# The order of PSUM reads and weight splits in a hybrid decoder layer: forget-gate, far-key and value units

## The chip, the cores and the metric

The kernel runs on the 8 cores of one Trainium2 chip. Each core computes 64 of the 512 tokens of one decoder layer, without talking to the others. The metric is the device time of the slowest core in microseconds (us), as the median over runs.

## The reference

```python
h = rms_norm(x, pre_mix_norm[l]);  proj = h @ w_in[l]
attn_cols, hg_cols, gate_cols = jnp.split(proj, split_at, axis=-1)
y_attn = attention_branch(attn_cols, rel_bias)      # 3 dilated groups, softmax merged over groups
y_hgrn = hgrn2_branch(hg_cols, lbs[l], hgrn_norm[l])# q, f, i, output gate; gated linear recurrence
merged = gates[:, :, 0] * (y_attn @ w_branch_attn[l]) + gates[:, :, 1] * (y_hgrn @ w_branch_hgrn[l])
x = x + rms_norm(merged @ w_out[l], post_mix_norm[l])
h = rms_norm(x, pre_ffn_norm[l])
x = x + rms_norm(conv_ffn(h, w_up[l], conv_w[l], conv_b[l], w_down[l]), post_ffn_norm[l])
```

In `hgrn2_branch` the forget gate is f = lb + (1 - lb) * sigmoid(...), and its products over the past weigh the recurrence. x has shape (1, 512, 1024), all in float32; d_ff is 2816.

## The kernel before

**Units.** All weights are one stream of 75 units of 128 x 2048 float32 (1 MB each), in the order of the table `UNITS`. SP loads them into slots of SBUF: a load waits until the unit that last used its slot is done on TensorE (PE), and until the load three places ahead has landed. The names say what a unit holds: F forget gate, I the recurrence's values, G merge gates, HQ the recurrence's queries, OG its output gate, K1, K2, K0 keys of the attention groups (K1 and K2 the far ones, dilated by 4 and 16; K0 the near one), Q1, Q2, Q0 their queries, V0 the near values, BH, BA, WO projections, U and D the ConvFFN.

**Split units.** F, I, K1, K2, K0 and V0 are needed for all past tokens and are multiplied in three passes: high times high, low times high, high times low. For each such unit ScalarE (ACT) writes `w_hi` from `raw` (`high_part`, L543) and VectorE (DVE) then writes `w_lo = raw - w_hi` (`low_part`, L661). PE's matmuls of these units stand at L940 to L942; units for the core's own queries run on plain weights (L1118). `SPLIT_AT` tells in front of which unit's other work on ACT and DVE the split of a later unit stands; each engine works strictly in this written order.

**PSUM.** PE fills banks 0 to 3 at the start, then 0 to 2 in a ring. A fill waits until the bank's last fill is read (`fill_read`). F,0 leaves its two halves in banks 0 and 1, F,1 in banks 2 and 3. I,0's first half goes to bank 0, G,0 and G,1 to bank 1, I,0's second half to bank 2; HQ,0 and HQ,1 follow G,1 in bank 1. PE's order is I,0 first half, G,0, I,0 second half, G,1, I,1 first half, HQ,0. The first half of K2,1 is in bank 1, and Q2,0 and Q2,1 fill that bank next.

**Around the change.** After the sum of squares of x, PE spreads the norm's factor over all partitions (`broadcast_rstd`), and DVE copies it from PSUM as `rstd_b`; every read of a projection multiplies by it. DVE reads F as `HF` (L756), ACT takes its tanh (L590), and `forget(h)` (L712 to L720) makes the gate products of head h; behind those of F,0 stand the bias lines (L776, L777), behind those of F,1 L781 to L785 and then G,1's read (L794). Later, DVE reads K2,1 (L761) and OG (`sl`, L725), and the recurrence's output is normed: ACT squares it (`o_sq`, L622), PE sums (L1272), DVE, GpSimd and DVE again make `rs_diag` (L830), and PE spreads it (L1276) ahead of K0,0. The score reads (`S`, L740) add the bias table.

**Behind the split units.** V0,1 is the last split unit. The load of WO,0 waits until V0,1 is done on PE (L456 below); 37 of the 75 loads come from there on.

Of the kernel before, what the change touches and what calls it, by code (L numbers as in the profile page):

```python
# [25 lines left out]
ALU = mybir.AluOpType  # L26
# [9 lines left out]
Q0 = SEQ - QN  # L36
KC = DM // P
HEADS, HD = 8, 64
HH = 4
# [36 lines left out]
AT = {u: n for n, u in enumerate(UNITS)}  # L76
# [8 lines left out]
def parts_of(n):  # L85

    name, i = UNITS[n]
    return 2 if name in PAST and name != "V0" else 1
# [10 lines left out]
def done(n, i=None):  # L99

    return PLACE[n, parts_of(n) - 1 if i is None else i] + 1
# [30 lines left out]
def bank_of(n, i=0):  # L132

    return BANKS[FILLS.index((n, i))]
# [35 lines left out]
def split_count(n):  # L170

    return sum(not plain(m) for m in range(n + 1))


def slot_plan(base, extra, once, skip=None):
    slots, before, uses = [], [], []
    ring, last, count = list(range(base)), {}, {}
    for n in range(N_UNITS):
# [5 lines left out]
        if n not in once:  # L184
# [11 lines left out]


SPLIT_AT = {0: ("I", 0), 1: ("I", 1), AT["I", 1]: ("K1", 0), AT["K1", 0]: ("K1", 1), AT["K1", 1]: ("K2", 0), AT["K2", 0]: ("K2", 1),
            AT["K2", 1]: ("K0", 0), AT["Q0", 0]: ("K0", 1), AT["Q0", 1]: ("V0", 0), AT["BH", 0]: ("V0", 1)}
SPLIT_AT = {n: AT[u] for n, u in SPLIT_AT.items()}  # L200


# [35 lines left out]
def build(nc, A):  # L238
    ctx = ExitStack()
    with ctx:  # L240
# [4 lines left out]
        def place(name, shape, dt=F32, at=None):  # L245
            size = int(np.prod(shape[1:])) * (1 if dt == U8 else 4)
            if at is None:
                at = top[0]
                top[0] = at + (size + 31) // 32 * 32
                assert top[0] <= limit, (name, top[0])  # L250
            return nc.alloc_sbuf_tensor_at(name, shape, dt, offset=at)
# [7 lines left out]
        def sem(name):  # L259
            return ctx.enter_context(nc.semaphore(name))  # L260
# [24 lines left out]
        HF = place("HF", [P, HH, SEQ], F32, hg_at)  # L285
# [20 lines left out]
        K0 = place("K0", [P, HH, NEAR], F32, near_at)  # L306
        V0 = place("V0", [P, 2, 512], F32, near_at + HH * NEAR * 4)
# [14 lines left out]
        rstd_b = place("rstd_b", [P, SEQ])  # L322
# [34 lines left out]
        def c(name):  # L357
            at, w = CON[name]
            return con[:, at:at + w]
# [3 lines left out]
        ps = ctx.enter_context(nc.psum_tensor("ps", [P, 8, 512], F32))  # L363
# [16 lines left out]
        def bc(ap, n):  # L380

            return ap.unsqueeze(1).to_broadcast([P, n, ap.shape[1]])

        def along(ap, t):

            return ap.unsqueeze(2).to_broadcast([P, ap.shape[1], t])
# [16 lines left out]
        hi_done, lo_done, unit_done = sem("hi_done"), sem("lo_done"), sem("unit_done")  # L403
        fill_read = {"act": sem("fill_read_act"), "dve": sem("fill_read_dve")}
# [20 lines left out]
        def teller(eng, step):  # L425

            told = {}

            def tell(ins, s):
                ins.then_inc(s, 1)  # L430
                told[id(s)] = told.get(id(s), 0) + 1
                eng.wait_ge(s, told[id(s)])

            return (lambda ins: tell(ins, step)), tell
# [5 lines left out]
        def residues(ap):  # L440
            return ap.rearrange("p (u r) -> p r u", r=RES)
# [208 lines left out]
        def _(dve):  # L650
            run, tell = teller(dve, dve_step)
# [7 lines left out]
            def low_part(n):  # L659
                dve.wait_ge(hi_done, split_count(n))  # L660
                tell(dve.tensor_tensor(w_lo[SLOT[n]][:, :], raw[SLOT[n]][:, :], w_hi[HI[n]][:, :].bitcast(F32), ALU.subtract), lo_done)  # L661
# [40 lines left out]
            dve.wait_ge(rstd_ready, 1)  # L702
            tell(dve.tensor_tensor(diag[:, :, :], bc(ident, 4), along(rt[:, 0:4], P), ALU.mult), diag_ready)
            run(dve.tensor_copy(causal[:, :], c("causal")))
            dve.wait_ge(bcast_done, 1)
            tell(dve.tensor_copy(rstd_b[:, :], ps[:, 4, :]), rstd_b_ready)
            run(dve.tensor_scalar(half_b[:, :], rstd_b[:, Q0:], 0.5, None, ALU.mult))
# [35 lines left out]

            for n in range(N_UNITS):
                name, i = UNITS[n]
                if n in SPLIT_AT:
                    low_part(SPLIT_AT[n])
                fill = per_query(bank_of(n), 4) if (n, 0) in FILLS else None
                if n == AT["K1", 0]:
                    dve.wait_ge(xq_ready, 1)  # L750
                if name in ("F", "K1", "K2", "K0"):
                    for j in range(2):
                        b = bank_of(n, j)
                        dve.wait_ge(unit_done, done(n, j))
                        if name == "F":
                            tell(dve.tensor_tensor(HF[:, 2 * i + j, :], ps[:, b, :], rstd_b[:, :], ALU.mult), fill_read["dve"])  # L756
                        elif name == "K0":
                            tell(dve.tensor_tensor(K0[:, 2 * i + j, :], ps[:, b, 0:NEAR], rstd_b[:, NEAR0:], ALU.mult),
                                 fill_read["dve"])
                        else:  # L760
                            tell(dve.tensor_tensor(K12[int(name[1]) - 1][:, 2 * i + j, :, :], residues(ps[:, b, :]),  # L761
                                                   residues(rstd_b[:, :]), ALU.mult), fill_read["dve"])
# [142 lines left out]
                if n in GELU_AFTER:  # L905
# [4 lines left out]
                    for j in range(2):  # L910
                        b = 4 * u + 2 + j
# [24 lines left out]
        def _(pe):  # L936
# [109 lines left out]
            def values_unit(n, name, i):  # L1046

                steps = [m for m, (value, half, _) in enumerate(VALUE_STEPS) if (value, half) == (name, i)]

                def weigh_tokens(m):  # L1050
# [133 lines left out]
            def recurrence_out():  # L1184
                pe.wait_ge(states_ready, 2)
                pe.wait_ge(intra_ready, 1)
                for h in range(HH):
                    pe.matmul(per_query(6, HH)[:, h, :], HV[:, 3, P * h:P * (h + 1)], intra[:, h, :], start=True, stop=False,
                              skip_group_check=True)
                    for i, (qs, _) in enumerate(chunk_queries):  # L1190
                        ins = pe.matmul(per_query(6, HH)[:, h, qs], st[:, i, h, :], qE[:, h, qs], start=False, stop=True,
                                        skip_group_check=True)
                ins.then_inc(o_done, 1)
# [211 lines left out]
```

## Time and profile before

| | before |
|---|---|
| median of 3 runs | 361.97 us (361.58 to 362.51) |
| profiled execution | 362.2 us |
| span of its slowest core (4), first to last instruction | 360.0 us |
| spans of cores 0 to 7 | 354.0, 355.4, 350.5, 357.4, 360.0, 354.9, 353.5, 357.4 us |
| PE, DVE, ACT busy in core 4 | 321.1, 162.8, 77.2 us |
| moved by DMA in core 4 | 86.73 MB |

The profiled execution is 2.2 us longer than the span of its slowest core; the rest lies ahead of the first and behind the last instruction. PE's busy time counts matmuls that overlap and run at either of its clock's levels, 1.2 and 2.4 GHz.

### The profile page before, as it was taken

To read this page: it belongs to the slowest core of one execution; us is meant where nothing else is said; L and a number is where in the kernel's file an instruction comes from. 1 tells how busy PE (TensorE), PEld (TensorE's weight loads), DVE (VectorE), ACT (ScalarE), POOL (GpSimd) and SP (SyncE) were. 2 spreads that over 40 slices of the span, in tenths; PEclk is the share of its full clock that TensorE was granted. 3 is DMA by queue.
4 is the path that set the end of the run, shared out by engine and by line. 5 is a ranking of instruction groups with operands and counts; after the bars stand their busy time and mean duration, and the time that the engine had idled before them with its cause. 6 is when DMAs were issued, how large, how long until landed. Compare 5 with 4: busy or idle time off the path is not lost.

```text
span 360.0 us, 10100 instructions; the slowest of 8 cores (350.5 to 360.0 us)
## 1 busy us (share of the span) xinstructions
PE 321.1 (89%) x4560; PEld 273.0 (76%) x4560; DVE 162.8 (45%) x297; ACT 77.2 (21%) x126; POOL 16.5 (5%) x29
## 2 busy tenths in 40 slices
PE   6999869998999999978949999999469899999892
PEld 2678769997888888867849798998457788877650
DVE  4493999230324337017292853233123363345362
ACT  4762312061220110022202372231000120001010
POOL 0011022500000000001000000001000000000000
PEclk9999898999999999998999999999996999999998
DMA  7999500999560726489899919999999999999101
GB/s 198 286 308 344 215 4 18 276 227 300 208 233 2 243 110 181 170 254 300 280 300 330 354 76 315 316 333 343 304 350 339 334 347 340 322 326 371 49 2 29
DMA packets 14122, 86.73 MB, mean 241 GB/s; under 512 B 1808, under 2 KB 1936, under 8 KB 4608
## 3 DMA queue, kind: packets, MB, share of 16 engines
q1 hardware_dynamic: 13088, 83.59, 70.1%
q0 software_dynamic: 848, 2.40, 3.4%
q8 instruction: 36, 0.59, 0.7%
q10 hardware_dynamic: 144, 0.11, 0.1%
q14 instruction: 6, 0.05, 0.0%
HBM read 85.80 MB, written 0.28 MB: 239 GB/s over the span
## 4 chain that ended last, share of the span: by engine, by line
PE 60%; issue 25%; DVE 10%; ACT 2%; DMA 2%; POOL 0%; POOLq 0%; DVEq 0%; ACTq 0%
PE ps L1118 14%; PE ps L940 10%; PE ps L942 10%; PE ps L941 9%; PE ps L1060 5%; DVE w_lo L661 3%; PE ps L1069 3%; PE ps L1003 2%; DMA raw<-in_stream 2%; PE ps L1168 1%; PE ps L1232 1%; ACT w_hi L543 1%; DVE S L740 1%; DVE mx L742 1%; PE ps L1113 1%
## 5 line engine op out<-in xcount | busy, mean ns | idle before, releaser
L940 PE MATMUL ps<-xw_hi,w_hi 128*128 128x512 f32 (+1 forms) x128 | 48.8, 381 | 4.5 <-issue 4.5
L941 PE MATMUL ps<-xw_lo,w_hi 128*128 128x512 f32 (+1 forms) x128 | 47.0, 367 | 0.0
L942 PE MATMUL ps<-xw_hi,w_lo 128*128 128x512 f32 (+1 forms) x128 | 47.0, 367 | 0.0
L1118 PEld LDWEIGHTS ps<-h,raw 128*64 128x64 f32 x1184 | 38.3, 141 | 7.2 <-issue 6.5
L1118 PE MATMUL ps<-xq,raw 128*64 128x66 f32 x1152 | 39.3, 228 | 4.8 <-issue 4.8
L661 DVE TENSOR_TENSOR w_lo<-raw,w_hi 128x2048 fp32r<-128x2048 f32 x10 | 22.9, 2292 | 45.4 <-ACT w_hi L543 45.0
L1118 PEld LDWEIGHTS ps<-xq,raw 128*64 128x64 f32 x1152 | 36.7, 142 | 8.6 <-issue 8.0
L1118 PE MATMUL ps<-h,raw 128*64 128x66 f32 x1184 | 40.1, 227 | 1.9 <-issue 1.9
L543 ACT ACTIVATE w_hi<-raw 128x2048 fp32r<-128x2048 f32 x10 | 19.1, 1914 | 75.2 <-DMA raw<-in_stream 49.9
L940 PE MATMUL ps<-w_hi,xw_hi 128*128 128x256 f32 (+1 forms) x96 | 29.1, 303 | 4.1 <-DVE HF L756 4.1
L940 PEld LDWEIGHTS ps<-xw_hi,w_hi 128*128 128x128 f32 x128 | 24.9, 194 | 9.4 <-issue 5.0
L941 PE MATMUL ps<-w_lo,xw_hi 128*128 128x256 f32 (+1 forms) x96 | 28.5, 297 | 0.0
L942 PE MATMUL ps<-w_hi,xw_lo 128*128 128x256 f32 (+1 forms) x96 | 28.5, 296 | 0.0
L942 PEld LDWEIGHTS ps<-xw_hi,w_lo 128*128 128x128 f32 x128 | 24.9, 195 | 3.9
L941 PEld LDWEIGHTS ps<-xw_lo,w_hi 128*128 128x128 f32 x128 | 25.0, 195 | 3.7 <-issue 0.2
L940 PEld LDWEIGHTS ps<-w_hi,xw_hi 128*128 128x128 f32 (+1 forms) x96 | 19.0, 198 | 4.9 <-DVE HF L756 2.9
L1130 PE MATMUL ps<-raw,a_raw 128*64 128x512 f32 x88 | 21.4, 599 | 1.1 <-DVE a_raw L912 1.1
L942 PEld LDWEIGHTS ps<-w_hi,xw_lo 128*128 128x128 f32 (+1 forms) x96 | 18.9, 197 | 0.0
L941 PEld LDWEIGHTS ps<-w_lo,xw_hi 128*128 128x128 f32 (+1 forms) x96 | 18.9, 196 | 0.0
L641 ACT ACTIVATE ge<-cv,par 128x64 f32<-128x64 f32 x22 | 7.7, 348 | 52.2 <-DVE cv L923 51.9
L1060 PE MATMUL ps<-PT,x_tok 128*128 128x136 f32 x128 | 18.1, 288 | 0.8 <-DVE PT L844 0.8
L1113 PE MATMUL ps<-h,raw 128*128 128x66 f32 x112 | 16.1, 285 | 1.8 <-issue 1.7
(173 smaller groups left out, 387.8 us busy)
## 6 DMA issues: line engine op xcount, KB each, us to landing
raw<-in_stream SPq DMA_DIRECT2D x73, 1024.0 KB, 9.7
x_raw<-in_xT SPq DMA_DIRECT2D x8, 256.0 KB, 7.4
x_tok<-in_xt SPq DMA_DIRECT2D x1, 2048.0 KB, 14.1
raw<-in_stream SPq DMA_DIRECT2D x4, 256.0 KB, 7.9
raw<-in_stream SPq DMA_DIRECT2D x2, 512.0 KB, 8.8
table<-lines_scratch POOLq DMA_DIRECT2D x8, 128.0 KB, 12.3
table<-lines_scratch POOLq DMA_DIRECT2D x4, 194.0 KB, 11.4
con<-in_consts SPq DMA_DIRECT2D x1, 369.5 KB, 11.0
```

The lines of the kernel that those rows point to most:

```text
L543: tell(act.activation(w_hi[HI[n]][:, :], raw[SLOT[n]][:, :], ACT.Copy), hi_done)
L641: ins = act.activation(ge[u % 2][:, j, :], cv[u % 2][:, j, :], ACT.Gelu, bias=conv[:, 3, 4 * u + j:4 * u + j + 1])
L661: tell(dve.tensor_tensor(w_lo[SLOT[n]][:, :], raw[SLOT[n]][:, :], w_hi[HI[n]][:, :].bitcast(F32), ALU.subtract), lo_done)
L940: pe.matmul(dst, w[0], m[0], start=first and i == 0, stop=False)
L941: pe.matmul(dst, w[0], m[1], start=False, stop=False)
L942: ins = pe.matmul(dst, w[1], m[0], start=False, stop=last and i == len(pairs) - 1)
L1003: pe.matmul(ps[:, 7, :], ones[:, :], qpad[0][:, :, :, :].rearrange("p t r j -> p (t r j)"), start=True, stop=True)
L1060: ins = pe.matmul(z_half(m, r // 2)[:, r % 2, :, :], x_tok[:, r, P * tile:P * (tile + 1)], PT12[:, g, :, r, :], start=True, stop=True)
L1069: ins = pe.matmul(head_values(h), raw[SLOT[n]][:, at + HD * h:at + HD * (h + 1)], z[m % 2][:, h, :, :], start=m == 0 and h < 2, stop=False ...
L1113: ins = pe.matmul(per_query(bank_of(*FILLS[q]), 4)[:, t, :], raw[SLOT[n]][:, at:at + P], src[:, first + k, cols], start=False, stop=False, ...
L1118: ins = pe.matmul(per_query(bank_of(*FILLS[q]), 4)[HD * (t % 2):HD * (t % 2) + HD, t // 2, :], raw[SLOT[n]][:, at:at + HD], src[:, first + ...
L1130: ins = pe.matmul(ps[OWN * half:OWN * (half + 1), 6, :], a_raw[i % 3][:, f, :], raw[SLOT[n]][:, at:at + 512], start=i == 0 and f == 0, sto ...
```

## The change

Four things are written in another order; no operation on data is added or removed. All four reads of F come before `forget(0)`. The low part of I,0 comes ahead of `rstd_b`. The split of K0,0 (high and low part) moves from in front of K2,1's work to in front of OG,0's, and that of V0,0 from in front of Q0,1's work to in front of K0,1's.

```diff
-            AT["K2", 1]: ("K0", 0), AT["Q0", 0]: ("K0", 1), AT["Q0", 1]: ("V0", 0), AT["BH", 0]: ("V0", 1)}
+            AT["OG", 0]: ("K0", 0), AT["Q0", 0]: ("K0", 1), AT["K0", 1]: ("V0", 0), AT["BH", 0]: ("V0", 1)}
...
             run(dve.tensor_copy(causal[:, :], c("causal")))
+            low_part(AT["I", 0])
             dve.wait_ge(bcast_done, 1)
...
-                if n in SPLIT_AT:
+                if n in SPLIT_AT and n > 0:
                     low_part(SPLIT_AT[n])
...
-                if name in ("F", "K1", "K2", "K0"):
+                if n == AT["F", 0]:
+                    for h in range(HH):
+                        dve.wait_ge(unit_done, done(AT["F", h // 2], h % 2))
+                        tell(dve.tensor_tensor(HF[:, h, :], ps[:, bank_of(AT["F", h // 2], h % 2), :], rstd_b[:, :], ALU.mult),
+                             fill_read["dve"])
+                if name in ("K1", "K2", "K0"):
```

DVE's order at the head of the kernel, before and then after. `w_lo_70` is the low part of I,0; L755 and L708 after are L756 and L707 before.

```order
L704 CAST causal<-con 128x32
L706 COPY rstd_b<-ps 128x512
L707 TENSOR_SCALAR half_b<-rstd_b 128x66
L661 TENSOR_TENSOR w_lo_70<-raw_51,w_hi_89 128x2048
L756 TENSOR_TENSOR HF<-ps,rstd_b 128x512 x2
L712 TENSOR_SCALAR HK<-HF,lb_n,lb_a 128x512
```

```order
L704 CAST causal<-con 128x32
L661 TENSOR_TENSOR w_lo_70<-raw_51,w_hi_89 128x2048
L707 COPY rstd_b<-ps 128x512
L708 TENSOR_SCALAR half_b<-rstd_b 128x66
L755 TENSOR_TENSOR HF<-ps,rstd_b 128x512 x4
L713 TENSOR_SCALAR HK<-HF,lb_n,lb_a 128x512
```

The split has gone ahead of the norm's copy, and the two reads of F,1 have joined those of F,0.

DVE's order around K0,0's split, before and then after. `w_lo1_69<-raw1_50,w_hi1_88` is K0,0's low part, `K2_95` the read of K2,1, `sl` that of OG.

```order
L813 COPY_PREDICATED intra_113<-causal_139,ps 32x4x32 x2
L661 TENSOR_TENSOR w_lo1_69<-raw1_50,w_hi1_88 128x2048
L761 TENSOR_TENSOR K2_95<-ps,rstd_b_142 128x512 x2
L725 TENSOR_TENSOR sl_148<-ps,half_b_145 128x264
L727 SCALAR_TENSOR_TENSOR sl_148<-th_155,sl_148 128x264
```

```order
L817 COPY_PREDICATED intra_113<-causal_139,ps 32x4x32 x2
L765 TENSOR_TENSOR K2_95<-ps,rstd_b_142 128x512 x2
L661 TENSOR_TENSOR w_lo1_69<-raw1_50,w_hi1_88 128x2048
L726 TENSOR_TENSOR sl_148<-ps,half_b_145 128x264
L728 SCALAR_TENSOR_TENSOR sl_148<-th_155,sl_148 128x264
```

K2,1's read now stands ahead of the split, which it stood behind.

ACT's order at the same place, before (-) and after (+). `w_hi_88` is K0,0's high part.

```order
 L543 ACTIVATE w_hi_87<-raw_50 128x2048
+L622 ACTIVATE o_sq<-ps 128x264
 L543 ACTIVATE w_hi_88<-raw_50 128x2048
-L622 ACTIVATE o_sq<-ps 128x264
 L612 ACTIVATE th<-sl 128x264
```

The square of the recurrence's output now comes ahead of K0,0's high part.

## Rows read from the trace of the kernel before

**Rows 1.** Stages of core 4: engines' busy us (instructions), TensorE's clock share, DMA share, GB/s.

```profile
38.00:45.00 7.00, 5.68 (x32) 4.90 (x32) 6.59 (x11) 3.17 (x3) 0.00 (x0) 0.76 0.53 193
54.00:58.00 4.00, 4.00 (x23) 4.00 (x22) 3.72 (x9) 1.07 (x3) 0.00 (x0) 0.57 0.00 0
200.00:207.00 7.00, 6.46 (x45) 5.15 (x44) 5.77 (x14) 3.24 (x9) 0.00 (x0) 1.00 1.00 358
207.00:213.00 6.00, 6.00 (x53) 6.00 (x53) 3.57 (x12) 4.50 (x13) 0.00 (x0) 1.00 0.19 81
213.00:342.00 129.00, 115.95 (x2173) 98.72 (x2172) 48.31 (x120) 20.05 (x47) 3.05 (x5) 0.97 0.92 307
```

**Rows 2.** Timeline of PE, core 4: start us, length us, line, tiles, [idle before, releaser].

```profile
40.50 0.55 PE L940 MATMUL ps<-w_hi,xw_hi 128*128 128x256 f32 x1 [1.32 <-DVE HF L756]
...
52.72 0.39 PE L940 MATMUL ps<-w_hi,xw_hi 128*128 128x256 f32 x1 [2.74 <-DVE HF L756]
...
68.12 2.09 PE L1118 MATMUL ps<-xq,raw 128*64 128x66 f32 x64
```

**Rows 3.** Timeline of DVE, core 4, from the norm's spread to G,1's read.

```profile
33.12 0.18 DVE L704 CAST causal<-con 128x32 uint8<-128x32 f32 x1
36.13 0.69 DVE L706 COPY rstd_b<-ps 128x512 f32<-128x512 f32 x1 [2.82 <-PE ps L981]
...
37.34 2.29 DVE L661 TENSOR_TENSOR w_lo<-raw,w_hi 128x2048 fp32r<-128x2048 f32 x1 [0.29 <-DVE half_b L707]
39.66 1.42 DVE L756 TENSOR_TENSOR HF<-ps,rstd_b 128x512 f32<-128x512 f32 x2
...
49.65 2.29 DVE L661 TENSOR_TENSOR w_lo<-raw,w_hi 128x2048 fp32r<-128x2048 f32 x1
51.98 1.42 DVE L756 TENSOR_TENSOR HF<-ps,rstd_b 128x512 f32<-128x512 f32 x2
53.50 0.55 DVE L712 TENSOR_SCALAR HK<-HF,lb_n,lb_a 128x512 f32<-128x512 f32 x1
...
65.09 0.43 DVE L794 TENSOR_TENSOR gate<-ps,half_b 128x264 f32<-128x264 f32 x1
```

**Rows 4.** Timeline of core 3: the same read of G,1, and PE's HQ,0.

```profile
66.22 0.43 DVE L794 TENSOR_TENSOR gate<-ps,half_b 128x264 f32<-128x264 f32 x1
...
67.77 2.09 PE L1118 MATMUL ps<-xq,raw 128*64 128x66 f32 x64
```

**Rows 5.** Chain that ended last, core 4, behind unit K2,1: start us, length us.

```profile
152.07 6.13 DMA raw<-in_stream
...
158.27 1.92 ACT w_hi L543
...
160.21 0.40 ACT o_sq L622
```

**Rows 6.** Timeline of PE, core 4, from the output norm to K0,0.

```profile
160.65 0.64 PE L1272 MATMUL ps<-ones,o_sq 128*66 128x2 f32 x8 [1.19 <-ACT o_sq L622]
163.76 5.34 PE L1118 MATMUL ps<-xq,raw 128*64 128x66 f32 x128 [2.47 <-issue]
...
169.39 0.45 PE L940 MATMUL ps<-xw_hi,w_hi 128*128 128x194 f32 x1
```

**Rows 7.** Timeline of DVE, core 4, the same stretch.

```profile
162.60 2.16 DVE L761 TENSOR_TENSOR K<-ps,rstd_b 128x512 f32<-128x512 f32 x2
...
167.71 0.43 DVE L830 TENSOR_TENSOR rs_diag<-con,rs 66x264 f32<-66x264 f32 x1 [0.70 <-POOL rs L504]
```

**Rows 8.** PE at K0,1 in core 4, then PE and DVE of core 2 there.

```profile
187.08 0.42 PE L940 MATMUL ps<-xw_hi,w_hi 128*128 128x194 f32 x1 [4.50 <-issue]
...
183.04 0.53 PE L940 MATMUL ps<-xw_hi,w_hi 128*128 128x194 f32 x1 [3.41 <-issue]
...
178.78 4.62 DVE L661 TENSOR_TENSOR w_lo<-raw,w_hi 128x2048 fp32r<-128x2048 f32 x2
```

**Rows 9.** Timeline of SP's DMA queue, core 4: loads of WO,0 and the next two.

```profile
212.82 1.28 SPq L469 DMA_DIRECT2D raw<-in_stream  x3
```

More of the change, by code:

```diff
@@ L754, in _ @@
                         dve.wait_ge(unit_done, done(n, j))
-                        if name == "F":
-                            tell(dve.tensor_tensor(HF[:, 2 * i + j, :], ps[:, b, :], rstd_b[:, :], ALU.mult), fill_read["dve"])
-                        elif name == "K0":
+                        if name == "K0":
                             tell(dve.tensor_tensor(K0[:, 2 * i + j, :], ps[:, b, 0:NEAR], rstd_b[:, NEAR0:], ALU.mult),
```

## The prediction

> **What bounds the kernel now.** I read the page first (spans, busy shares), then the chain that ended last, the stages, and the timelines of PE, DVE, ACT and SP where the chain changes engine. The slowest core, 4, falls in two parts at 213 us. Behind it the DMA engines are busy 0.92 of 129 us while PE is busy 116 us of them [rows 1]: the last 37 of 75 weight units are being streamed, and PE mostly waits for them or for its own issue. That stretch starts when SP may load WO,0, at 212.82 us [rows 9], the moment V0,1's last matmul is done. Just before it the DMA engines idle: share 1.00 from 200 to 207 us, 0.19 from 207 to 213 [rows 1]. So they wait for PE there, and an earlier end of V0,1 starts the stream earlier by as much, up to about 6 us beyond what the loads before it also gain. Ahead of 213 us PE works almost without pause, so what counts is where it stops. In core 4 it stops 1.32 us before I,0's first half and 2.74 us before its second half, both ended by DVE's read HF [rows 2]; 1.19 us for `o_sq` and 2.47 us before Q2,0 [rows 6]; and 4.50 us before K0,1 [rows 8].
>
> **The head, edits one and two.** The first stop: PE was free at 40.50 - 1.32 = 39.18 us. It needs bank 0, which HF's first read frees at 39.66 + 0.71 = 40.37 us, because the split of I,0 (2.29 us) stands between `half_b` and that read [rows 3]. After the change the split starts behind the cast, 33.12 + 0.18 = 33.30 us, and ends at 35.6. DVE was idle for 2.82 us until 36.13 [rows 3], so the split costs nothing: that wait for PE's spread covers it with 0.5 us to spare. Without that cover it would put the 2.29 us back. The first read then stands at 37.1 and frees bank 0 at 37.8, before PE wants it: the stop of 1.32 us goes.
>
> The second stop waits for bank 2, which the third read frees. It was at 51.98 + 0.71 = 52.69 us, behind `forget(0)`, `forget(1)`, the lines and I,1's split; with four reads in a row (0.71 us each) it comes at 39.2. The stop of 2.74 us goes too. The gain on PE is 4.06 us, plus clock: from 54 to 58 us the granted share is 0.57, that is mostly 1.2 GHz, right behind the 2.74 us stop [rows 1]. I take this fall to go with the stop: (1 - 0.57) * 4 = 1.7 us. The other fall, 0.76 over 38 to 45 us (1.7 us), began around the first stop, but small matmuls stand ahead of it as well; I count none of it, and up to 1.7 us more as the bound. PE alone would so gain 4.06 + 1.7 = 5.8 us and start HQ,0 at 68.12 - 5.8 = 62.3 us.
>
> But HQ,0 needs bank 1, which G,1's read frees, and that stands on DVE behind both pairs of `forget`. What is late next is this. The reads end at 37.1 + 4 * 0.71 = 39.95 us; `forget(0)` started at 39.66 + 1.42 + 0.1 = 41.2 before, so the first pair gains 1.2 us. The second pair started at 53.50, behind a split that ended at 51.94 and two reads; now it starts right behind the split, at 51.94 - 1.2 + 0.05 = 50.8: 2.65 us earlier. G,1's read ended at 65.09 + 0.43 = 65.52 and will end at 62.9 [rows 3]. So HQ,0 starts at 62.9 instead of 68.12: **5.2 us** in core 4. In core 3, whose two stops are shorter, G,1's read ended at 66.65 and HQ,0 started at 67.77 [rows 4]; the same 2.65 us give 64.0, **3.8 us**. The head is then bound by DVE, and PE waits up to 2 us at HQ,0 where its clock stays up. The tanh of F,1 and its reads wait for nothing new: F,1 was done before PE's spread, at 36 us. Loads wait for PE's units, so SP, the table's loads on GpSimd's queue and the splits of I,1 to K2,1 move along with PE.
>
> **K0,0's split, edit three.** K0,0's load can only be issued when K2,1 is done, at 152.07 us, and needs 6.13 us; the high part ends at 160.19 [rows 5], the low part at 162.6, just ahead of the reads [rows 7]. That does not change. What changes is what waited behind it. `o_sq` goes ahead of the high part and can run when the recurrence is out, about 155.6: the 1.19 us stop goes. K2,1's two reads (162.60, 2.16 us long) run when their banks are full, by 153.2 us. PE's 2.47 us stop before Q2,0 is marked "issue", but it ended at 163.76, and the first of the two reads, which frees the bank that Q2,0 fills, ended at 163.7 [rows 6, 7]: I take it for that wait, and it goes. The next thing PE needs is `rs_diag`. It follows on DVE from the split through OG's read, so it gains the 2.2 us of the two reads alone: 167.71 + 0.43 - 2.2 = 165.9 us. PE by then: L1272 from 159.46, done at 160.1; 128 matmuls in 4.1 to 5.3 us (5.34 before, partly at the low level) [rows 6], so 164.2 to 165.4. It waits for `rs_diag`, and K0,0 starts 0.36 us behind it, at 166.3 instead of 169.39: **3.1 us** in core 4. Where `rs_diag` already ended PE's wait the gain is its 2.2 us. Bounds: 1.3 (PE's clock falls there and it, not `rs_diag`, is late) to 3.7 (both stops in full). OG's read, tanh and the norm keep their distance behind the split.
>
> **V0,0's split, edit four.** It stood behind K0,1's in one pair of 4.62 us. PE restarts 4.50 us late at 187.08 in core 4; but in core 2 it restarts at 183.04, before the pair ends at 178.78 + 4.62 = 183.40, and 2 us behind K0,1's own split [rows 8]. So the pair's second half is not what PE waits for, and moving it is worth 0. It ends well ahead of V0,0's matmuls either way. The bound is the 2.3 us it takes.
> The Trainium skill, Runtime: NRT & Kernel Launch, section Instruction fetch mechanics, says that the sequencer fetches the next block of instructions while it executes the current one and that the cost of a block's boundary is mostly hidden. By that rule the 4.50 us would need another cause, the pair of splits the nearest, and the sum would be 2.3 us more; core 2's row speaks against it.
>
> **The sum.** Core 4: 5.2 + 3.1 + 0 = 8.3 us off 362.2, 353.9 us. Core 3: 3.8 + 2.2 = 6.0 us off its span of 357.4, which leaves 351.4, beside 360.0 - 8.3 = 351.7 for core 4: both would then be the slowest. The stream behind 213 us is shared memory traffic of all cores, and core 4 should not gain more there than the cores on average, near 6.5. I take 7 us between the two: 362.0 - 7.0 = **355.0 us**. The profiled execution (362.2) is 0.2 us above the median.
>
> **The rivals.**
> - *The DMA takes the second term back.* K0,0's load starts at K2,1's end before and after, so the loads from there to 207 us gain nothing from edit three. Then the idle 6 us before WO,0's load shrink by 3.1 and hold. If the transfers stretch instead, the second term is lost and 362.0 - 4.5 = 357.5 remains. For it: share 1.00 at 200 to 207 us. Against it: the 6 us. The Trainium skill, HBM Reference, section Specifications, gives about 358 GB/s for a core when both of a pair stream; the trace agrees, 358 GB/s in that stretch [rows 1].
> - *A larger gain.* PE's wait at K0,1 follows the pair of splits after all, or the clock stays up at the head everywhere: 2 to 3 us more, 352.3 us. For it: PE restarts behind the pair's end in core 4 [rows 8]; against it core 2, and the DVE bound at HQ,0.
> - *No change.* The stream behind 213 us ends when it ends, since its rate is set by all cores together. 362 us. Against it: the idle before it.
> - *Slower.* The cores reach the stream closer together and crowd it: 129 us at 307 GB/s carry 39.6 MB [rows 1]; 7 us are lost when the rate falls to 39.6 / 136 = 291 GB/s, and below this the kernel is slower: 364 us at 287. Nothing in the rows points to such a fall, but the rate is not the kernel's to choose.
>
> **How the numbers follow.** The forecast case (4.8 to 9 us off, 353 to 357.2) gets 0.68; the larger gain 0.09; DMA taking it back, 357.2 to 360.5, 0.12; no change, within 0.3% (1.1 us, about what a measurement of this kernel can tell), 0.06; slower 0.05. The range 352.2 to 359.0 leaves out the last two and parts of the others. Faster by over 0.3%: 0.89; same 0.06; slower 0.05.
>
> **What would show it.** Head: no PE stop ended by HF; HQ,0's first matmul right behind G,1's read at 62.9 to 64, with a PE wait of 0 to 2 us before it; the clock's fall at 54 us gone. A stop still ended by HF, or `rstd_b` later than before, would refute edits one and two. K0,0: `o_sq` right behind the recurrence, no wait between L1272 and Q2,0, a wait of up to 1.7 us ended by `rs_diag`, K0,0 14.3 us behind K2,1's end instead of 17.3. V0,0: the restart at K0,1 as late behind the scores as before. End: WO,0's load at about 204.5 us in core 4, and the rest of the time as long as before, 147 us; if it grows, the DMA rivals hold.

## The result, and the profile after

The changed kernel took **358.19 us** (median of 4 runs, 356.71 to 359.44), the kernel before 362.02 beside it on the same chip. The ratio is 0.9892, with a 95% interval of 0.9852 to 0.9932. A second set of runs gave 358.46 us and 0.9901 [0.9866, 0.9937]. So the change is faster by 3.8 us, 1.1%, where 7.0 us were forecast. The profiled execution took 359.44 us, and core 5, not core 4, is the slowest in it (span 357.2 us). All ratios and mean spans here leave out executions in which the cores of one die ran over 1% longer than the others at a lower clock, or which lay over 1.5% above the fastest; of e8, e11 and e12 below that was half or more, so that e11 has no ratio and the stages of e8 are read from its cores 0 to 3, which kept their clock.

Means over the eight cores of each profiled execution, in us:

| | before | after | after, again |
|---|---|---|---|
| HQ,0 starts | 67.6 | 63.9 | 64.1 |
| K2,1 ends | 151.5 | 147.8 | 148.5 |
| K0,0 starts, behind K2,1's end | 16.1 | 13.8 | 13.7 |
| K0,0's start to V0,1's end | 43.4 | 44.7 | 44.5 |
| V0,1 ends | 211.0 | 206.3 | 206.7 |
| from there to the end | 144.3 | 145.7 | 144.7 |
| span | 355.4 | 352.0 | 351.4 |

The first three lines came nearly as forecast in the mean. The fourth is where gain was given back.

**The head.** The views stand in the order of [rows 1] to [rows 4]. First the stages of core 4: from the left the stretch in us, its length, busy us and instructions of PE, PEld, DVE, ACT and POOL, TensorE's clock share, DMA share, GB/s. Line numbers have shifted by a few (L940 is L944 now, L1118 is L1122, L756 is L755).

```profile
38.00:46.00 8.00, 8.00 (x82) 7.11 (x83) 7.55 (x14) 5.04 (x7) 0.00 (x0) 1.00 0.40 148
...
46.00:56.00 10.00, 10.00 (x164) 9.73 (x159) 9.41 (x18) 1.31 (x3) 4.04 (x6) 1.00 0.18 57
...
200.00:206.00 6.00, 6.00 (x53) 6.00 (x52) 3.75 (x13) 4.66 (x14) 0.00 (x0) 1.00 0.00 0
206.00:351.00 145.00, 127.59 (x2333) 105.75 (x2331) 55.78 (x138) 22.23 (x53) 3.59 (x6) 0.95 0.81 275
```

PE, core 4: the first matmul of I,0, and HQ,0.

```profile
39.27 0.39 PE L944 MATMUL ps<-w_hi,xw_hi 128*128 128x256 f32 x1
...
63.09 2.09 PE L1122 MATMUL ps<-xq,raw 128*64 128x66 f32 x64 [1.86 <-issue]
```

DVE, core 4: the split, the four reads in a row, G,1's read.

```profile
33.51 2.29 DVE L661 TENSOR_TENSOR w_lo<-raw,w_hi 128x2048 fp32r<-128x2048 f32 x1
36.29 0.69 DVE L707 COPY rstd_b<-ps 128x512 f32<-128x512 f32 x1 [0.49 <-PE ps L985]
37.02 0.20 DVE L708 TENSOR_SCALAR half_b<-rstd_b 128x66 f32<-128x66 f32 x1
37.25 2.87 DVE L755 TENSOR_TENSOR HF<-ps,rstd_b 128x512 f32<-128x512 f32 x4
...
62.55 0.43 DVE L798 TENSOR_TENSOR gate<-ps,half_b 128x264 f32<-128x264 f32 x1
```

No stop of PE is ended by HF any more. In core 4 the clock share is 1.00 from 38 to 56 us where it was 0.76 and 0.57 in places, and in core 4 HQ,0 starts 0.11 us behind the gate read's end (62.98), at 63.09: 5.0 us earlier than in [rows 2]. In core 5 it is otherwise. The rows are PE's HQ,0, DVE's gate read and the stage of the first fall in that core:

```profile
64.79 1.39 PE L1122 MATMUL ps<-xq,raw 128*64 128x66 f32 x40
...
63.16 0.43 DVE L798 TENSOR_TENSOR gate<-ps,half_b 128x264 f32<-128x264 f32 x1
...
38.00:46.00 8.00, 8.00 (x37) 6.80 (x38) 7.55 (x14) 4.43 (x5) 0.00 (x0) 0.58 0.60 222
```

Here the read was done at 63.59 and PE came 1.2 us later, without a wait. Its clock fell in front of I,0 although there is no stop there. In cores 2, 5 and 6 the share is 0.57 to 0.59 over 38 to 46 us: in them HQ,0 is bound by PE at its lower level (1.2 GHz), and starts at 64.7 to 64.9 us. In cores 1, 3 and 7 the share is 0.79, and PE waits 0.4 us at HQ,0. Only cores 0 and 4 keep 1.00 and wait 1.86 us.

**K0,0.** PE of core 4, as [rows 6] and [rows 8]:

```profile
155.60 0.59 PE L1276 MATMUL ps<-ones,o_sq 128*66 128x2 f32 x8
156.12 3.96 PE L1122 MATMUL ps<-xq,raw 128*64 128x66 f32 x128
160.01 0.71 PE L1280 MATMUL ps<-rs_diag,ones 66*128 66x264 f32 x2
160.36 0.45 PE L944 MATMUL ps<-xw_hi,w_hi 128*128 128x194 f32 x1
...
172.28 2.08 PE L1122 MATMUL ps<-xq,raw 128*64 128x66 f32 x63 [2.55 <-issue]
...
179.96 0.53 PE L944 MATMUL ps<-xw_hi,w_hi 128*128 128x194 f32 x1 [4.50 <-issue]
```

ACT and DVE of core 4, as [rows 5] and [rows 7]:

```profile
150.34 0.39 ACT L622 ACTIVATE o_sq<-ps 128x264 f32<-128x264 f32 x1 [28.16 <-PE ps L1195]
151.54 1.91 ACT L543 ACTIVATE w_hi<-raw 128x2048 fp32r<-128x2048 f32 x1 [0.81 <-DMA raw<-in_stream]
...
153.55 2.29 DVE L661 TENSOR_TENSOR w_lo<-raw,w_hi 128x2048 fp32r<-128x2048 f32 x1 [5.63 <-ACT w_hi L543]
...
158.78 0.43 DVE L834 TENSOR_TENSOR rs_diag<-con,rs 66x264 f32<-66x264 f32 x1 [0.70 <-POOL rs L504]
...
172.36 2.29 DVE L661 TENSOR_TENSOR w_lo<-raw,w_hi 128x2048 fp32r<-128x2048 f32 x1
```

`o_sq` runs right behind the recurrence and ahead of the high part; the two stops of [rows 6] (1.19 and 2.47 us) are gone. K0,0 starts 13.6 us behind K2,1's end (146.75), where it was 17.3. But `rs_diag` was done at 159.21, 0.8 us before PE came for it: PE was late here, not DVE. Two things that the forecast held fixed had moved in core 4. The high part started 4.8 us behind K2,1's end, where it was 6.2, because the load was faster; and L1276 started 8.85 us behind it, where the forecast had 7.4, with a clock share of 0.70 from 149 to 152 us. Then PE stops 2.55 us before the second matmul of Q0,1 (0.83 before the change) and 4.50 us at K0,1, as before. K0,1's split ended at 172.36 + 2.29 = 174.65, 5.3 us before PE restarted: it is not what PE waits for.

SP's load of WO,0 in core 4, as [rows 9], 6.7 us earlier:

```profile
206.13 5.61 SPq L469 DMA_DIRECT2D raw<-in_stream  x4
```

**The slowest core.** PE of core 5, its stages at 83 and 165 us, and ACT's high part of K0,0:

```profile
82.34 0.51 PE L1122 MATMUL ps<-xq,raw 128*64 128x66 f32 x10 [2.08 <-issue]
...
165.24 1.01 PE L1280 MATMUL ps<-rs_diag,ones 66*128 66x264 f32 x2 [2.62 <-DVE rs_diag L834]
...
83.00:87.00 4.00, 4.00 (x14) 3.17 (x13) 0.39 (x1) 1.02 (x2) 0.00 (x0) 0.58 1.00 297
...
165.00:172.00 7.00, 6.76 (x40) 6.42 (x42) 2.20 (x6) 1.91 (x1) 0.00 (x0) 0.54 0.99 307
...
157.52 1.91 ACT L543 ACTIVATE w_hi<-raw 128x2048 fp32r<-128x2048 f32 x1 [2.65 <-DMA raw<-in_stream]
```

K2,1 ended at 150.89 here, so K0,0's load and high part came 6.6 us behind it, against 4.8 us in core 4. PE then waited 2.62 us for `rs_diag`, the only wait for it of more than 0.2 us in this execution, and worked at the lower level for most of the next 7 us. The stop of 2.08 us at 82 us is of another kind, which the experiments name: a wait for PE's instructions. This core ended V0,1 at 210.2 us, 0.4 us earlier than before, while the mean gained 4.7.

### The profile page after: what moved, and what is told of

Same layout as the page of the kernel before. It is cut to its first block, busy times and chain, and to the rows that moved or that the text cites. A ratio compares the mean times of both kernels' runs of the same rounds, so it can differ in the third digit from the quotient of the medians.

```text
span 357.2 us, 10100 instructions; the slowest of 8 cores (349.1 to 357.2 us)
## 1 busy us (share of the span) xinstructions
PE 325.3 (91%) x4560; PEld 276.0 (77%) x4560; DVE 162.9 (46%) x297; ACT 77.2 (22%) x126; POOL 16.5 (5%) x29
## 4 chain that ended last, share of the span: by engine, by line
PE 64%; issue 24%; DVE 6%; DMA 2%; ACT 2%; POOL 0%; POOLq 0%; DVEq 0%; ACTq 0%
PE ps L1122 13%; PE ps L944 11%; PE ps L946 11%; PE ps L945 11%; PE ps L1064 5%; PE ps L1073 3%; PE ps L1007 3%; DVE w_lo L661 2%; DMA raw<-in_stream 2%; PE ps L1172 1%; PE ps L1236 1%; ACT w_hi L543 1%; DVE S L741 1%; PE ps L1000 1%; DVE mx L743 1%
## 5 line engine op out<-in xcount | busy, mean ns | idle before, releaser
L944 PE MATMUL ps<-xw_hi,w_hi 128*128 128x512 f32 (+1 forms) x128 | 50.5, 395 | 3.4 <-issue 3.4
L946 PE MATMUL ps<-xw_hi,w_lo 128*128 128x512 f32 (+1 forms) x128 | 48.8, 381 | 0.0
L945 PE MATMUL ps<-xw_lo,w_hi 128*128 128x512 f32 (+1 forms) x128 | 48.8, 381 | 0.0
L1122 PEld LDWEIGHTS ps<-h,raw 128*64 128x64 f32 x1184 | 37.1, 137 | 6.1 <-issue 5.4
L1122 PEld LDWEIGHTS ps<-xq,raw 128*64 128x64 f32 x1152 | 35.8, 139 | 5.9 <-issue 5.2
L1122 PE MATMUL ps<-xq,raw 128*64 128x66 f32 x1152 | 38.3, 225 | 2.1 <-issue 2.1
L1122 PE MATMUL ps<-h,raw 128*64 128x66 f32 x1184 | 38.8, 223 | 0.8 <-issue 0.8
L944 PEld LDWEIGHTS ps<-xw_hi,w_hi 128*128 128x128 f32 x128 | 26.4, 206 | 8.1 <-issue 3.9
L945 PEld LDWEIGHTS ps<-xw_lo,w_hi 128*128 128x128 f32 x128 | 26.5, 207 | 4.0 <-issue 0.2
L946 PEld LDWEIGHTS ps<-xw_hi,w_lo 128*128 128x128 f32 x128 | 26.4, 206 | 4.0
L944 PE MATMUL ps<-w_hi,xw_hi 128*128 128x256 f32 (+1 forms) x96 | 28.9, 302 | 0.0
L1134 PE MATMUL ps<-raw,a_raw 128*64 128x512 f32 x88 | 21.4, 599 | 1.1 <-DVE a_raw L916 1.1
L944 PEld LDWEIGHTS ps<-w_hi,xw_hi 128*128 128x128 f32 (+1 forms) x96 | 18.7, 194 | 1.0 <-issue 0.8
L765 DVE TENSOR_TENSOR K<-ps,rstd_b 128x512 f32<-128x512 f32 x8 | 8.7, 1088 | 22.6 <-PE ps L946 22.5
```

The lines of the kernel that those rows point to most:

```text
L944: pe.matmul(dst, w[0], m[0], start=first and i == 0, stop=False)
L945: pe.matmul(dst, w[0], m[1], start=False, stop=False)
L946: ins = pe.matmul(dst, w[1], m[0], start=False, stop=last and i == len(pairs) - 1)
L1122: ins = pe.matmul(per_query(bank_of(*FILLS[q]), 4)[HD * (t % 2):HD * (t % 2) + HD, t // 2, :], raw[SLOT[n]][:, at:at + HD], src[:, first + ...
L1134: ins = pe.matmul(ps[OWN * half:OWN * (half + 1), 6, :], a_raw[i % 3][:, f, :], raw[SLOT[n]][:, at:at + 512], start=i == 0 and f == 0, sto ...
```

## The experiments

Each kernel was timed in several rounds beside the kernel before. The time is that of the slowest core, which varies; so the mean of the eight cores' spans over the executions is given too. It was 356.4 us for the kernel before in the first two sets (e1 to e4, e5 to e8) and 357.7 in the third (e9 to e12), and 351.1 for the changed kernel in e1; in the four executions of the result it was 351.6.

**One part of the change at a time.** The theory is the prediction's sum: a term for the head, one for K0,0, nothing for V0,0. The rival is that a part's gain at its own place is taken back further on. The changed kernel again and three of its parts alone part them.

> The changed kernel once more, on the chip and in the rounds of its parts. Theory A (all gain comes at the head and at K0,0, some of it given back by later stops of PE): 3 to 5 us faster than before. Theory B (the measured 3.9 us was the luck of where TensorE's clock falls): within 2 us of before.

> Edits one and two alone: the four forget-gate reads in a row, and I,0's split ahead of rstd_b; the splits of K0,0 and V0,0 where they stood. Theory A: HQ,0 starts 2 to 5 us earlier by core, 3.7 in the mean, as in the changed kernel, and the kernel is 2 to 4 us faster. Theory B: no more than 1 us. Rival C (the head gains nothing because the stream of loads sets the end): 0.

```diff
 # against after
-            AT["OG", 0]: ("K0", 0), AT["Q0", 0]: ("K0", 1), AT["K0", 1]: ("V0", 0), ...
+            AT["K2", 1]: ("K0", 0), AT["Q0", 0]: ("K0", 1), AT["Q0", 1]: ("V0", 0), ...
```

> Edit three alone: K0,0's split behind K2,1's reads. Theory A: K0,0 starts 2 to 3 us earlier against K2,1's end, but PE's stop before the second matmul of Q0,1 grows by 1 to 2 us, so V0,1 ends 1 to 2 us earlier and the kernel is 1 to 2 us faster. If nothing is given back: 2 to 3 us faster.

```diff
 # against before
-            AT["K2", 1]: ("K0", 0), AT["Q0", 0]: ("K0", 1), AT["Q0", 1]: ("V0", 0), ...
+            AT["OG", 0]: ("K0", 0), AT["Q0", 0]: ("K0", 1), AT["Q0", 1]: ("V0", 0), ...
```

> Edit four alone: V0,0's split in front of K0,1's reads instead of Q0,1's. Theory A: PE's restart at K0,1 is as late behind the scores of K2 as before (3.4 to 4.5 us), 0 us. Rival D (PE waits there for the pair of splits): the stop shrinks by up to 2.3 us and the kernel is 2 us faster.

```diff
 # against before
-            AT["K2", 1]: ("K0", 0), AT["Q0", 0]: ("K0", 1), AT["Q0", 1]: ("V0", 0), ...
+            AT["K2", 1]: ("K0", 0), AT["Q0", 0]: ("K0", 1), AT["K0", 1]: ("V0", 0), ...
```

| | ratio [95%] | mean span | HQ,0 | K0,0 behind K2,1 | K0,0 to V0,1's end |
|---|---|---|---|---|---|
| before | 1 | 356.4 | 67.6 | 16.1 | 43.4 |
| e1, all four | 0.9901 [0.9866, 0.9937] | 351.1 | 64.1 | 13.7 | 44.5 |
| e2, head only | 0.9928 [0.9904, 0.9952] | 352.9 | 64.3 | 16.1 | 43.0 |
| e3, K0,0 only | 0.9966 [0.9934, 0.9997] | 355.4 | 67.7 | 13.6 | 44.6 |
| e4, V0,0 only | 1.0017 [0.9990, 1.0045] | 356.4 | 67.5 | 16.1 | 44.1 |

The head is worth 2.6 us of time (3.5 of mean span). The edit at K0,0 brings its 2.5 us at K0,0, but the stretch behind it is 1.2 us longer: 1.2 us of time remain (0.1 to 2.4 by the interval), 1.0 of mean span. V0,0's move is worth nothing. The last column is one execution each. It is 42.9 to 44.1 us in the five kernels with a late K0,0 (before, e2, e4, and e5 and e6 below), and 44.1 to 44.7 in the four with an early one (after, e1, e3, e7 below): means 43.4 and 44.5. So 1.1 us given back is clear in the mean and not in a single pair of executions. Where it grows, e3's PE in core 4 shows in part, with a stop in front of Q0,1's second matmul and one at K0,1:

```profile
173.77 2.08 PE L1118 MATMUL ps<-xq,raw 128*64 128x66 f32 x63 [1.04 <-issue]
...
180.90 0.53 PE L940 MATMUL ps<-xw_hi,w_hi 128*128 128x194 f32 x1 [3.95 <-DVE w_lo L661]
```

The second stop is put down to the split on DVE here, but that split was done at 177.67 us, 3.2 us before PE went on.

**The two halves of the head.** Only the reads together, or only the split ahead.

> Edit one alone: four forget-gate reads in a row, I,0's split still between half_b and them. Theory A: the stop before I,0's first half stays (about 1.1 us by core), the one before its second half (2.3 us) goes, and DVE's chain to G,1's read gains its wait again, 0.3 us at most; 1.5 to 2.5 us faster than before.

```diff
+                if n == AT["F", 0]:
+                    for h in range(HH):
+                        dve.wait_ge(unit_done, done(AT["F", h // 2], h % 2))
+                        tell(dve.tensor_tensor(HF[:, h, :], ...
-                if name in ("F", "K1", "K2", "K0"):
+                if name in ("K1", "K2", "K0"):
```

> Edit two alone: I,0's split ahead of rstd_b, the reads of F,1 still behind the work on F,0. Theory A: the stop before I,0's first half goes, but the third read comes only 2.3 us earlier while PE comes 1.1 us earlier, so the other stop shrinks to about 1 us; PE gains 2.3 us, the kernel 1.5 to 2.5 us. The two edits overlap: together they gave 2.6 us.

```diff
+            low_part(AT["I", 0])
             dve.wait_ge(bcast_done, 1)
...
-                if n in SPLIT_AT:
+                if n in SPLIT_AT and n > 0:
```

e5 took 0.9979 [0.9946, 1.0013] of the time before (mean span 355.6), e6 0.9917 [0.9882, 0.9952] (353.6). First PE of e5's core 4, I,0's first half; then of e6's core 4, I,0's second half:

```profile
41.04 0.36 PE L943 MATMUL ps<-w_hi,xw_hi 128*128 128x256 f32 x1 [1.33 <-DVE HF L754]
```

```profile
53.35 0.38 PE L941 MATMUL ps<-w_hi,xw_hi 128*128 128x256 f32 x1 [1.51 <-DVE HF L757]
```

So the reads remove the second stop, and the split removes the first, as the prediction had it. With the split alone the third read comes earlier too, so that the second stop disappears in four of eight cores and is 1.5 to 3.0 us in the rest. The split alone brings 2.8 us of mean span, the reads alone 0.8, both 3.5: in the end they nearly add up. Both expectations had 1.5 to 2.5 us of time; the reads alone stayed below (0.2%, not clear of noise), the split alone brought more (0.8%, 3.0 us). Part of why the reads bring so little shows at HQ,0: in e5 all eight cores wait there for G,1's read, 0.9 to 1.6 us.

**G,1's read.** Is the head bound by DVE, as the prediction said?

> The changed kernel with G,1's read put behind forget(3), ahead of the reciprocal. Theory A (HQ,0 waits for that read in the cores where TensorE's clock stayed up): those cores start HQ,0 up to 1.9 us earlier, the others not at all; the kernel 0 to 1 us faster than the changed one. Theory C (HQ,0 is bound by DVE in all cores, as the prediction had it for most): all cores 1 to 2 us earlier.

```diff
+                    dve.wait_ge(unit_done, done(AT["G", 1]))
+                    tell(dve.tensor_tensor(gate[:, 0:4, :], per_query(bank_of(AT["G", 1]), 4), bc(half_b[:, :], 4), ALU.mult),
+                         fill_read["dve"])
```

e7 took 357.53 us, 0.9864 [0.9823, 0.9905], mean span 350.0: 1.1 us less mean span than the changed kernel, while the intervals of the two ratios overlap. PE of core 0, HQ,0, and of core 4:

```profile
61.30 2.09 PE L1125 MATMUL ps<-xq,raw 128*64 128x66 f32 x64
...
64.46 1.74 PE L1125 MATMUL ps<-xq,raw 128*64 128x66 f32 x52
```

Without the wait, HQ,0 starts at 61.0 to 62.1 us in the three cores whose clock stays up and at 63.3 to 64.5 in the five others. Set beside the waits of the changed kernel, DVE's order costs 1.9 us where the clock stays up, 0.4 us where its share is 0.79, and nothing where it is below 0.6.

**Do PE's instructions come late?** The stop at K0,1 is 3.1 to 5.3 us long in 71 of 72 cores of the nine kernels above, wherever DVE's splits stand. It ended 1.5 to 5.3 us behind K0,1's own split in every core of before, after and e1 to e4. The page of the changed kernel has this line, packets and MB of a queue of instructions:

```profile
q8 instruction: 36, 0.59, 0.7%
```

That is 16 KB each. PE has 9243 instructions in the trace (weight loads, matmuls, and its waits on semaphores), so one packet belongs to 256 of them (36 times 256 is 9216), and that the queue is PE's is inferred from this. Counted so, the stops fall where one block of 256 ends, in every core. For core 4 of after: when PE crossed from one block into the next, the packet that follows (of the block after that one), and when PE entered that block:

```
PE crosses      next packet, start to end     PE enters its block, behind packet's end
157.69 us       161.93 to 162.87              164.26, 1.39 us
164.26          169.84 to 170.77              172.28, 1.51 (stop of 2.55)
172.28          177.50 to 178.43              179.95, 1.53 (stop of 4.50, K0,1)
```

Each packet starts 4.2 to 5.6 us behind the crossing, beside weight loads at a DMA share near 1.00. A block then takes 6.6 to 8.0 us to come, but 128 matmuls of the query units with their weight loads, 256 instructions, run in 3.96 us (row at 156.12 above). So from K0,0 to K0,1 PE goes at the pace at which its instructions come; in the kernel before the same three crossings took 166.65 to 187.08 in core 4, 20.4 us, now 157.69 to 179.95, 22.3 us. Over all cores of the nine kernels this is 20.3 us with a late K0,0 and 21.4 with an early one. The stops from K0,0 to K0,1 explain half of that difference (4.6 and 5.1 us in sum). The other half is longer work between them, and its cause stays open; in core 5 of after the clock share from K0,0 to K0,1 was 0.82.

Theory E says: an edit that takes away PE's other waits just in front of this stretch is partly given back in it. The head's 3.5 us, which move the stretch as a whole, are not (e2: 43.0). The rival: the stops belong to the splits and reads on DVE. Kernels with fewer, wider matmuls test it (3 of Q0's 4 k-tiles at 128 columns instead of twice 64: 96 instructions fewer, more matmul time).

> The changed kernel with three quarters of Q0,0's and Q0,1's matmuls 128 columns wide instead of pairs of 64: 96 fewer instructions for PE's queue, about 2.9 us more matmul time between K0,0 and K0,1. Theory E (PE's stops before Q0,1's second matmul and before K0,1 are waits for its instructions, at fixed places in the stream): the stop at K0,1 goes or moves behind it, and from K0,0 to K0,1 it takes 1 to 3 us less than in the changed kernel in spite of the added matmul time. Rival F (the stops are waits for a semaphore or a fixed cost of the scores): that stretch takes 2.9 us more, and the stops stay where they are.

```diff
-                wide = (3,) if name == "U" and i < WIDE_UP else ()
+                wide = (3,) if name == "U" and i < WIDE_UP else (1, 2, 3) if name == "Q0" else ()
```

> The changed kernel with Q0,0 and Q0,1 issued partly 128 columns wide: 96 fewer instructions on PE, about 2.9 us more matmul time. The first run of it was mostly disturbed; this one repeats it. Theory E (instructions arrive late in the dense stretch from Q2,0 to K0,1): the stop before K0,1 stays under 1 us and the time is 348 to 352 us, ratio near 0.97. Rival (the first run's ratio was luck of a few executions): the time is 355 to 359 us.

> The kernel before with the same wide Q0,0 and Q0,1, none of the four edits. Theory E: the supply of instructions binds before as well (stop of 3.9 us at K0,1), so this alone gains 2 to 3 us (359 to 360 us), and the four edits on top of it gain more than the 3.8 us they gain alone: 7 to 10 us, since the far-keys edit is no longer given back. Rival (the wide form helps whatever stands before, by the same amount everywhere): about 8 us off, 354 us, and the edits still add 3.8 us.

 

(The same line, in the kernel before.)

> The changed kernel with both additions: G,1's read behind forget(3), and Q0,0 and Q0,1 partly wide. If both add up: 0.6 to 1 us below the wide kernel, 348 to 351 us. Rival (the earlier start is given back at the next instruction stop): the same as the wide kernel.

(The same line, with e7's read.)

> The changed kernel with 96 fewer instructions on PE, but ahead of the dense stretch, in HQ,0 and HQ,1. The dense stretch keeps its number of instructions; only the places at which PE stops in it move. Theory E in the form that the number of instructions inside the stretch counts: the sum of stops from Q2,0 to K0,1 stays within 1 us of the changed kernel's, and the time within 1.5 us of 358.2, since HQ costs up to 2.9 us more matmul. Rival (it is where the stops fall, and a shift by 96 is what helped): the stops fall and the time is near 351 us.

```diff
+                wide = (3,) if name == "U" and i < WIDE_UP else (1, 2, 3) if name == "HQ" else ()
```

| | ratio [95%] | mean span | stops from K0,0 to K0,1 | K0,0 to V0,1's end |
|---|---|---|---|---|
| after | 0.9892 [0.9852, 0.9932] | 351.1 | 5.3 | 44.7 |
| e8, Q0 wide | 0.9705 [0.9637, 0.9772] | 345.2 | 0.65 | 39.5 |
| e9, again | 0.9722 [0.9666, 0.9777] | 345.7 | 0.65 | 39.7 |
| e10, before, Q0 wide | 0.9828 [0.9777, 0.9880] | 352.0 | 0.65 | 40.0 |
| e11, e7 and Q0 wide | none; 352.2 and 349.4 us | 344.9 | 0.6 | 39.5 |
| e12, HQ wide | 0.9760 [0.9705, 0.9815] | 349.0 | 2.8 | 40.0 |

PE of e9's core 1 at K0,1, and DVE's split of K0,1 there:

```profile
176.23 0.36 PE L944 MATMUL ps<-xw_hi,w_hi 128*128 128x194 f32 x1 [0.65 <-DVE w_lo L661]
...
173.89 2.29 DVE L661 TENSOR_TENSOR w_lo<-raw,w_hi 128x2048 fp32r<-128x2048 f32 x1
```

Now PE restarts 0.05 us behind the split's end (176.18), and so it does in all eight cores of e9 and of e10 (0.05 to 0.06). The stop of 3.1 to 4.5 us is down to 0.65, and only now is the split what PE waits for. A second cost goes with it: behind the long stop TensorE worked at its lower level. After in core 1, then e9 in core 1, the 4 us from the restart:

```profile
179.00:183.00 4.00, 3.81 (x20) 3.81 (x21) 3.06 (x2) 0.00 (x0) 0.00 (x0) 0.60 0.96 348
```

```profile
176.00:180.00 4.00, 3.77 (x33) 3.77 (x34) 3.79 (x7) 0.00 (x0) 0.00 (x0) 1.00 1.02 346
```

e8 and e9 bear out what Theory E says of the stops (e9's ratio came as expected, its time of 353.4 us lies above the expected 352, beside a kernel before that was slower too). e10 says the same of the kernel before: its stop at K0,1 was instructions too. But the sizes that e10 was to show missed. The wide form alone is worth 1.7% there, some 6 us, where 2 to 3 were expected, and 1.7 to 2.0% in the changed kernel. In time the four edits are worth 1.1% on top of it as without it (0.9722 / 0.9828 = 0.989), where 7 to 10 us were expected; this is what the rival had, the same gain everywhere. By mean span the edits are worth 352.0 - 345.7 = 6.3 us on wide Q0 and 5.3 without, which would fit some 1 us taken back in the stretch; in e9 the slowest core lies further above the mean (7.9 us, e10 5.5). So that the gain given back returns with the wide form is not shown in time. e10 also shows the small thing that moving V0,0's split can be worth. PE of core 1 inside K0,1:

```profile
183.90 0.36 PE L940 MATMUL ps<-xw_hi,w_hi 128*128 128x194 f32 x1 [0.65 <-DVE w_lo L661]
...
187.08 0.36 PE L940 MATMUL ps<-xw_hi,w_hi 128*128 128x194 f32 x1 [0.26 <-DVE qpad L801]
```

K0,1 to V0,1's end is 24.59 us in e10 and 24.08 in e9 in every core: 0.5 us, seen only once the instructions are in time. Half of it is the stop of 0.26 us, which e9 has not.

e12 corrects the theory. It takes the 96 instructions away ahead of the stretch, which keeps its own number; if only the number counted, the stops would have stayed. They halved, K0,0 to V0,1's end fell as far as in e9, and the ratio is 0.976 although HQ's wider matmuls cost the head 2 us (K2,1 ends at 150.4). PE of core 1, the end of Q0,1, shows the stop in its new place:

```profile
178.57 1.15 PE L1122 MATMUL ps<-xq,raw 128*64 128x66 f32 x15 [2.94 <-issue]
```

So where a block ends matters as much as how many instructions there are: the stop moved from K0,1's first matmul to 15 matmuls before Q0,1's end. One reason why that place is cheaper is in the trace. Behind the stop TensorE works at its lower level here too, but over Q0,1's last matmuls and the scores, and K0,1 runs at the upper one. Core 1 of e12, the 4 us from the stop and the next 4:

```profile
178.00:182.00 4.00, 3.43 (x83) 2.92 (x84) 2.16 (x4) 0.00 (x0) 0.00 (x0) 0.57 1.07 350
182.00:186.00 4.00, 4.00 (x39) 4.00 (x38) 3.90 (x4) 0.00 (x0) 0.00 (x0) 1.00 1.02 344
```

From K0,1's start to V0,1's end it takes 24.1 us in e12 as in e9, and 26.5 in after. In e9 the blocks end at the same two places as in e12, and only there are the matmuls of Q0 wide: the stop of 2.4 to 2.9 us that six cores of e12 have in Q0,1 is 0.4 us in one core there and gone in the others. So the wide matmuls remove the stop, but their own time is nearly as long, and most of the gain in this stretch (39.7 and 40.0 us against 44.7) comes with the place.

e11's spans are near those of e9 (344.9 us in the mean of two executions, 345.7 of five), so no clear gain of e7's read on top of e9 is shown. The best kernel is Q0 wide: 2.8 to 3.0% faster than before, where the change alone is 1.0 to 1.1% faster.

## Why the prediction was right, and where it was off

The sign and the range (352.2 to 359.0) held; the size was 7.0 us and came out at 3.8. Step by step:

- *The two stops of the head go.* Right, in all eight cores, each by the edit named. The clock's fall at 54 us went with the second; only cores 0, 4 and 6 had had it.
- *HQ,0 right behind G,1's read, 5.2 us in core 4 and 3.8 in core 3.* Right in those cores (5.0 and 4.4) and for the reason given, as e7 showed. But the sum took core 4 and core 3 for all. The first fall of the clock, which I left out of the count, is gone only in cores 0 and 4. It is half as long in cores 1, 3 and 7 and stays in cores 2, 5 and 6, with no stop in front of it; in these three PE is late, not DVE, and the gain is 1.8 to 2.7 us. Mean: 3.7.
- *K0,0 3.1 us earlier in core 4, 2.2 elsewhere.* The two stops went as described, and the distance behind K2,1 fell by 3.7 in core 4 and 2.4 on average. The mean is for the reason given: behind K2,1's end `rs_diag` came 2.2 us earlier, and the load and high part as before (5.2 us in both). The 3.7 of core 4 is partly luck, since 1.4 us of it is the faster load, and the forecast wait for `rs_diag` did not come there. The assumption that failed stands behind it: that this gain passes on to V0,1. Some 1.2 us were given back between K0,0 and V0,1's end, about half of it in PE's stops in front of Q0,1's second matmul and K0,1. The term is worth 1.2 us of time alone (e3), where 2.2 to 3.1 were in the sum. This is what the forecast missed most.
- *V0,0's split 0.* Right (e4: 1.0017), and so was the reason that the pair isn't what ends the 4.50 us stop. What does end it I did not ask; the row said "issue", and I took that as a remainder and not as a finding. The Trainium skill, Runtime: NRT & Kernel Launch, section Instruction fetch mechanics, has blocks of 256 instructions, each fetched while the one before is executed, which agrees with the packets here; that the cost of a boundary is mostly hidden does not hold in this stretch, where stops of 2.55 and 4.50 us end 1.5 us behind a packet. The rival that I drew from it, that the 4.50 us must have another cause, is refuted by this.
- *The tail as long as before, WO,0's load at 204.5 us in core 4.* The tail held to about 1 us (145.7 and 144.7, before 144.3), so the rivals' stretched transfers are not seen: the time lies near the first one's 357.5, but the loss at K0,0 arose ahead of V0,1, not in the transfers behind it. What the prediction and I overlooked there: PE stops at the ends of its blocks in the tail too. Stops longer than 0.3 us, each ending 0.7 to 1.6 us behind such a packet, sum to 8.1 us per core in before and 8.9 in after, more than in all that lies ahead. The longest of core 4:

```profile
249.75 1.04 PE L1122 MATMUL ps<-merged,raw 128*64 128x66 f32 x14 [4.15 <-issue]
```

  Whether they cost time beside the loads, which keep the DMA engines busy there, no run tests. WO,0's load came at 206.1, the 1.6 us behind the forecast being the stops above.
- *The slowest core.* I argued with core 4 and let the mean of cores stand for the time. In e1's set the time was 6.1 us above the mean span before and 7.5 after, so of 5.3 us of mean span 3.9 reached the time; in the four executions of the result it was 6.6 after, so the difference is not firm. The slowest core is the one in which a late load or a stop brings the lower clock, as in core 5 above; an edit at one place doesn't remove that. How often this falls where is not told by so few executions.

## What to carry to other kernels

When a stop is marked "issue", or named after work that was done long before, and stands at the same instruction in every core and every variant, count the instructions between such stops before looking for a wait: here it was one block of 256, and the edit just in front of it was partly given back there. Sum a gain at the point where the next resource takes over (here V0,1's end), over all cores and not over the slowest of one execution. And where PE runs many short matmuls beside saturated loads, fewer and wider matmuls can win though they cost matmul time: 96 instructions fewer gained 1.7%, more than the four edits together, and a good part of that came from moving the place at which a block ends.

## What the runs showed of the hardware

- PE's instructions come in 16 KB packets over the same DMA engines as the weights. From K0,0 to K0,1 a packet started 3.0 to 5.9 us behind the crossing in all cores of before and after (0.5 us at 150 us in core 4 of after). In all cores of before, after, e2, e3 and e9, the median was 4.0 us where the DMA share of the next 3 us was above 0.9, and 0.7 us where it was below 0.3. In the stretch a packet took about 1 us, and where PE had stopped it went on 1.2 to 1.6 us behind the packet's end.
- The clock fell around I,0's start in six of eight cores of after (share over 38 to 46 us 0.79 in cores 1, 3 and 7, 0.57 to 0.59 in 2, 5 and 6) without any stop of PE from 34 us on; 2-column matmuls (L974) and short ones (L993) stand there. In cores 0 and 4, with the same instructions, it stayed at 1.00. What decides it is open.
- A stop of 3.4 us at K0,1 was followed by 4 us at a clock share of 0.60 (core 1 of after); one of 0.65 us there by 1.00 (e9). Once, in core 5 of e1, a stop of 3.1 us was followed by 1.00.
